# Four unread products in the last merge of each half of the delta rule, and first loads and splits in another order

## The chip, the core and the metric

The kernel runs on one core of a Trainium2 chip. The metric is the device time of one execution in microseconds (us). TensorE (PE in the profile; PEld is its loading of weights) multiplies, VectorE (DVE), ScalarE (ACT) and GpSimd (POOL) work on the elements, and SyncE (SP) issues most of the loads. Each engine runs its own instructions in order and waits for the others on semaphores.

## What is computed

Two transformer layers (a gated delta-rule mixer, then an mLSTM mixer, each with a squared-ReLU MLP) and a modulated block with retention and attention, over 528 tokens (16 meta and 512 input) of 1024 features, all in float32. The part that matters here is the chunked delta rule of the first layer, of 16 value heads:

```
a = where(strict, einsum(k_beta, k) * decay, 0)
sol = triangular_solve(a + eye, rhs, lower, unit_diagonal)     # chunk by chunk
v_new = u - w @ state;  o = q_dec @ state + attn @ v_new
state = state * last + k_dec^T @ v_new
```

and the very first step, `rms_norm(h, attn_norm[0])` ahead of the first projection.

## The kernel before

**Projections.** Weights come in half blocks of 128x2048 values (1 MB), one per `load` on SP's queue, into `raw`. ACT rounds each into `whi` (`act_split`, L322), DVE takes the rest into `wlo` (`dve_split`, L329), and `pe_hb` (L306) multiplies three terms, whi*xhi, whi*xlo and wlo*xhi, over two pieces of 264 tokens. A full block of two tiles is 96 matmuls. `whi` and `wlo` have two slots: block n+2 is split once TensorE is done with block n.

**The start.** SP issues `par` (the parameters, 139 KB), half block 0 (the delta rule's gates, one tile), `ident` (64 KB) and half block 1. ACT's queue issues the tokens `h` in four parts of two tiles each, with a semaphore for each (`x_in0` to `x_in3`). `par` and `ident` raise one semaphore, `in`; ACT, DVE and TensorE wait until it shows both (`IN_FIRST` = 2*16). Then ACT makes for each of the eight tiles of tokens `xa_hi` (L390, times the norm's weight) and the squares `n_sq` (L391), and splits half block 0 after the fourth tile and half block 1 after the eighth. DVE makes `xa_lo` (L397) behind each `xa_hi`, with its splits in the same places. GpSimd adds up the squares of tiles 0 to 6 (`pool_norm`, L381). TensorE multiplies the gates' block (`pe_hb` waits per tile for `norm_lo`), then half block 1; between the two tiles of that it sums the squares over the features (`pe_norm_sums`, L357), and inside the second tile it spreads the roots (`pe_norm_rows`, L366).

**The delta rule.** `pe_gdn` runs ten halves (five chunks of 106 tokens, eight heads each), each written out, with two groups x of four heads. A half turns v and k, multiplies by the state, runs a projection block in the first six halves (`z_block`; in the later ones sums of squares, L1027, stand in some of its places), then three merges l = 0, 1, 2 of the triangular inverse. In a merge TensorE turns `g_U` (L1107, not in merge 0), ACT copies it to `g_TV` (L1239), TensorE multiplies (L1117) into banks 0 and 4, ACT copies to `g_B1` (L1243), TensorE multiplies (L1127) into banks 2 and 6, and DVE puts the result into `g_U` (L1404, in the last merge L1406). Merges 0 and 1 work on 106x106 tiles, merge 2 on 64x64 and 42x64. Behind the merges come L1141 (needs `g_U`), the next products of k and q (L1009, L1019), the output (L1153, L1154) and the state (L1159). Between its merge work DVE also makes the small inverses of a later half (L1341, L1345, L1353). All these products are float32, of which the profile has two records each; those of L1107 have one.

Of the kernel before, what the change touches and what calls it, by code (L numbers as in the profile page):

```python
# [11 lines left out]
ACT = mybir.ActivationFunctionType  # L12


P = 128
D = 1024
KT = D // P
# [102 lines left out]
def build_program(nc, A, out):  # L120
    with ExitStack() as ctx:
# [142 lines left out]
        SHIFTED = [(0, N_META - 4, SH), (1, N_META - 4 + SH, SH)]  # L264
        SHIFT_COLS = slice(N_META - 4, N_META)

        IN_ALL = (2 + 2 + 3 + 2 + 6) * 16
        IN_FIRST = 2 * 16

        def fixed_wait(eng):  # L270

# [89 lines left out]
        def pe_norm_rows(pe, turn, pieces, to=6):  # L361

            chunks, size = token_chunks(pieces)
            pe.wait_ge(S("norm_rstd"), turn + 1)
            for n, (bank, a, _) in enumerate(chunks):
                mm = pe.matmul(ps[:, to + bank, a:a + size], stat[0:size, n:n + 1].to_broadcast([size, P]), ident[0:size, 0:size],  # L366
                               start=True, stop=True)
            mm.then_inc(S("norm_all"), 1)

        def pe_norm(pe, turn, pieces, sq=n_sq, to=6):  # L370

# [339 lines left out]
        def pe_gdn_in(pe):  # L711
            pe.sem_inc(S("head_all"), 2)

            def project(i, s, during=None, between=None):
                pe_hb(pe, gdn_hb(i, s), xa_hi, xa_lo, FULL, "conv_x", i * 4 + 2 * s, during=during, between=between)

            def sums(i, s, ahead=0):

                for c in range(2):
                    n = 2 * s + c - ahead  # L720
                    pe_head_sums(pe, i * 4 + (n + 1), i * 2, n, 2 * GQK, l2_sq, c, FULL)

            pe_hb(pe, HalfBlock(HB_GDN_GATES), xa_hi, xa_lo, FULL, "conv_x", 0, tiles=1, per_k=("norm_lo", 0), at_=4)
            pe_hb(pe, gdn_hb(0, 0), xa_hi, xa_lo, FULL, "conv_x", 0, between=lambda: pe_norm_sums(pe, 0, FULL),
                  during=((1, KT // 2), lambda: pe_norm_rows(pe, 0, FULL)))
            project(0, 1)
            pe.wait_ge(S("gates_z"), 2)
            sums(0, 0)
            with pe.Fori(1, HALF_IN) as i:
                project(i, 0)  # L730
                sums(i, 1, ahead=4)
                project(i, 1)
                sums(i, 0)
            pe_gdn_gates(pe)
            project(HALF_IN, 0)
            sums(HALF_IN, 1, ahead=4)
            project(HALF_IN, 1, during=((1, KT // 2), lambda: pe_l2_rows(pe)))
            for i in range(HALF_IN + 1, 2 * HALF_IN):
                for s in range(2):
                    project(i, s, between=lambda: pe_l2_tiles(pe, i, s, 0))  # L740
                    pe_l2_tiles(pe, i, s, 1)
# [227 lines left out]
        def groups_of(t):  # L969

            return [(x, 2 * (t % 2) + x) for x in range(2)]
# [30 lines left out]
        def pe_gdn(pe, join):  # L1002
# [49 lines left out]
            def half(t):  # L1052
# [40 lines left out]
                for l in range(MERGES):  # L1093
                    first, second = (slice(0, LOW), slice(LOW, CH)) if l == 2 else (slice(0, CH), slice(0, CH))
                    n, m = first.stop, second.stop - second.start
                    if l:
                        for x, g in groups_of(t):
                            pe.wait_ge(S("g_Uup"), 2 * MERGES * t + 2 * (l - 1) + x + 1)
                            if l == 1:
                                if z < N_Z:  # L1100
                                    pe.wait_ge(S("z_ev"), 2 + nth(z, x))
                                elif t < HALVES - 1:
                                    pe.wait_ge(S("g_A"), nth(t + 1, x))
                                else:
                                    pe.wait_ge(S("head_st"), 16 + 8)
                            for q in range(4):
                                mm = pe.transpose(ps[first, 4 * x + 1, q * CH:q * CH + n], g_U[first, 4 * x + q, first], ident[first, first])  # L1107
                            mm.then_inc(S("g_uT"), 1)
                    for x, g in groups_of(t):
                        if l:  # L1110
                            pe.wait_ge(S("g_T"), 4 * t + 2 * (l - 1) + x + 1)
                        else:
                            pe.wait_ge(S("g_exp"), 2 * t + 2)
                            if t < CHUNK_END:
                                pe.wait_ge(S("g_kd"), nth(t, x))
                        for q in range(4):
                            mm = pe.matmul(ps[second, 4 * x, q * CH:q * CH + n], g_AT[t % 2][first, 4 * x + q, second], g_TV[first, 4 * x + q, first],  # L1117
                                           start=True, stop=True)
                        mm.then_inc(S("g_P"), 1)
                    for x, g in groups_of(t):  # L1120
                        pe.wait_ge(S("g_Pc"), 2 * MERGES * t + 2 * l + x + 1)
                        if l == 0:
                            pe.wait_ge(S("qk_decayed"), nth(t, x))
                            if z < N_Z:
                                pe.wait_ge(S("z_ev"), 2 + nth(z, x))
                        for q in range(4):
                            mm = pe.matmul(ps[first, 4 * x + 2, q * CH:q * CH + m], g_B1[second, 4 * x + q, first], g_U[second, 4 * x + q, second],  # L1127
                                           start=True, stop=True)
                        mm.then_inc(S("g_XU"), 1)
                    if l == 0 and t == HALVES - 1:  # L1130
                        roots_rows()
                    if (t, l) in SUMS_IN:
                        for x in range(2):
                            if l == 0:
                                pe.wait_ge(S("g_A"), nth(t + 1, x))
                            sums(SUMS_IN[t, l], x)
# [1782 lines left out]
        def _(sp):  # L2919
# [5 lines left out]
            def load_at(n):  # L2925
# [2 lines left out]
                    out, m = divmod(n - HB_GDN_OUT, N_Z)  # L2928
                    index = HB_GDN_OUT + m // 4 * 8 + out * 4 + m % 4
                load(1 if ONE_RAW <= n < ONE_RAW_END else n % 2, index, n % 2)  # L2930
            sp.dma_start(par[:, :], A["params"]).then_inc(S("in"), 16)
            load(0, 0)
            sp.dma_start(ident[:, :], A["ident"]).then_inc(S("in"), 16)
            load(1, 1)
            with sp.Fori(1, (HB_GDN_OUT + 1) // 2) as i:
                for s in range(2):
                    sp.wait_ge(S("w_lo"), i * 2 + (s - 1))
# [40 lines left out]
        def _(act):  # L2978
# [4 lines left out]
            act.sem_inc(S("conv_x"), 2)  # L2983
            act.sem_inc(S("in_ev"), 2)
            act.sem_inc(S("ctx_ev"), 2)
            act.wait_ge(S("in"), IN_FIRST)
            for k in range(KT):
                act.wait_ge(S(f"x_in{k // 2}"), 16)
                act_squares(act, 0, h, FULL, tiles=(k,), scaled=lambda k: prm("attn_norm0", k))
                if k == KT // 2 - 1:  # L2990
                    act_split(act, HalfBlock(0))
            act_split(act, HalfBlock(1))
            for step in [
                lambda: (act_split(act, HalfBlock(2)), act_norm_stats(act, 0, FULL), act_gdn_in(act)),
                lambda: (act_gdn(act), act_gdn_out(act),
# [23 lines left out]
        @block.vector  # L3019
        def _(dve):  # L3020
            st = Stages(dve, "DVE")
            dve.wait_ge(S("in"), IN_FIRST)
            for k in range(KT):
                dve_scaled_low(dve, 0, h, FULL, lambda k: prm("attn_norm0", k), (k,))
                if k == KT // 2 - 1:
                    dve_split(dve, HalfBlock(0))
            dve_split(dve, HalfBlock(1))
            for step in [
                lambda: dve_gdn_in(dve),
# [21 lines left out]
        @block.tensor  # L3051
        def _(pe):
            st = Stages(pe, "PE")
            pe.wait_ge(S("set"), 2)
            pe.wait_ge(S("in"), IN_FIRST)
            for step in [
                lambda: pe_gdn_in(pe),
                lambda: (pe_gdn(pe, st.join),
                         pe_two_layers(pe, 2, HB_MLP0, 4, FULL, norm=1, sums=1),
                         pe_mls_in(pe),  # L3060
                         pe_mls(pe),
                         pe_mls_rows(pe),
                         pe_mls_out(pe),
                         pe_two_layers(pe, 6, HB_MLP1, 4, LATE, norm=3, sums=3, squared=("out_ev", KT + 2)),
                         pe_b2_in(pe)),
                lambda: pe_ret(pe),
                lambda: pe_att(pe),
                lambda: (pe_b2_out(pe),
                         pe.wait_ge(S("shift_lo"), 2),
                         pe_two_layers(pe, 10, HB_MLP2, 4, LATE, norm=6, peel=True, sums=6, squared=("out_ev", 2 * KT + 2), up=SHIFTED),  # L3070
                         pe_norm(pe, 7, LATE)),
            ]:
                step()
                st.end(join=st.n > 0)
# [138 lines left out]
```

## Time and profile before

| | us |
|---|---|
| median of 3 runs | 2564.32 (2562.88 to 2564.44) |
| the profiled execution, its own time | 2567.58 |
| its span | 2565.5 |
| PE busy in the span | 2460.6 (96%) |
| DVE busy | 1427.1 (56%) |
| ACT busy | 837.7 (33%) |
| mean granted TensorE clock | 0.975 |

The span runs from the first to the last instruction; the profiled execution's own time is 2.1 us longer. Clocks are shares of 2.4 GHz; 0.5 is 1.2 GHz. In a timeline row stand start, duration, engine, line and operation, and in brackets the idle time before it and what ended it. The duration of several pipelined matmuls holds the tail of the last one, so the next row can start before it ends.

### The profile page before, as it was taken

How to read it: one execution, taken by the hardware profiler on the slowest of the kernel's cores; microseconds unless marked ns; L12 is line 12 of the kernel's file. 1: busy time of each engine (PE TensorE's matmuls, PEld its weight loads, DVE VectorE, ACT ScalarE, POOL GpSimd, SP SyncE). 2: the span in 40 equal slices, each digit the busy share in tenths (PEclk: the TensorE clock that was granted, in tenths of full speed). 3: DMA queues.
4: the chain of work that ended last, by engine and by line, in shares of the span. 5: the costliest groups of instructions: out<-in, count | busy, mean ns of one | idle time of the engine just before them, and what ended most of it. 6: DMA issues, size and time to landing. Idle time of an engine off the chain costs nothing.

```text
span 2565.5 us, 41100 instructions
## 1 busy us (share of the span) xinstructions
PE 2460.6 (96%) x17237; PEld 2235.8 (87%) x17237; DVE 1427.1 (56%) x1958; ACT 837.7 (33%) x1196; POOL 262.5 (10%) x203
## 2 busy tenths in 40 slices
PE   6999999999999999999998999999999899999998
PEld 6999999998999999999987888888997446988996
DVE  6778665654553443552475666767366564544443
ACT  4433443544332221322223322224323353322332
POOL 2000223323100000010021000002012101000001
PEclk9999999988999999999998999999999999999999
DMA  3212433334322222221201444543311001222221
GB/s 136 82 69 80 120 91 90 75 74 162 117 83 83 99 82 92 88 100 67 81 1 66 149 161 166 180 155 140 107 64 36 17 1 38 89 87 99 98 83 66
DMA packets 93885, 235.70 MB, mean 92 GB/s; under 512 B 60074, under 2 KB 61700, under 8 KB 69556
## 3 DMA queue, kind: packets, MB, share of 16 engines
q1 hardware_dynamic: 88208, 201.40, 23.6%
q10 hardware_dynamic: 5540, 32.30, 3.5%
q8 instruction: 107, 1.75, 0.3%
q14 instruction: 30, 0.25, 0.0%
HBM read 222.00 MB, written 11.67 MB: 91 GB/s over the span
## 4 chain that ended last, share of the span: by engine, by line
PE 87%; DVE 8%; ACT 3%; issue 2%; DMA 1%; ACTq 0%; DVEq 0%; SPq 0%
PE ps L306 68%; PE ps L1127 1%; PE ps L1141 1%; PE ps L310 1%; PE ps L1117 1%; PE ps L2762 1%; PE ps L2780 1%; PE ps L2770 1%; DVE c_DA L2027 1%; PE ps L1153 1%; PE ps L1154 1%; ACT whi L322 1%; DVE g_tmp L1341 1%; PE ps L1159 1%; PE ps L1075 1%
## 5 line engine op out<-in xcount | busy, mean ns | idle before, releaser
L306 PE MATMUL ps<-xa_hi,whi 128*128 128x264 f32 (+2 forms) x2944 | 654.6, 297 | 31.2 <-DVE wlo L329 19.9
L306 PE MATMUL ps<-xa_lo,whi 128*128 128x264 f32 (+2 forms) x2944 | 650.1, 295 | 0.0
L306 PE MATMUL ps<-xa_hi,wlo 128*128 128x264 f32 (+2 forms) x2944 | 649.2, 295 | 0.0
L306 PEld LDWEIGHTS ps<-xa_hi,whi 128*128 128x128 f32 x2944 | 469.0, 190 | 49.0 <-DVE wlo L329 22.1
L322 ACT ACTIVATE whi<-raw 128x2048 fp32r<-128x2048 f32 x161 | 307.4, 1909 | 564.5 <-PE ps L306 551.3
L306 PEld LDWEIGHTS ps<-xa_lo,whi 128*128 128x128 f32 x2944 | 468.2, 190 | 11.0
L306 PEld LDWEIGHTS ps<-xa_hi,wlo 128*128 128x128 f32 x2944 | 467.5, 190 | 10.9
L329 DVE TENSOR_TENSOR wlo<-raw,whi 128x2048 fp32r<-128x2048 f32 x161 | 370.2, 2299 | 185.6 <-ACT whi L322 183.0
L306 PE MATMUL ps<-xb_lo,whi 128*128 128x264 f32 (+1 forms) x1280 | 384.4, 341 | 0.0
L306 PE MATMUL ps<-xb_hi,whi 128*128 128x264 f32 (+1 forms) x1280 | 382.4, 339 | 1.8 <-DVEq L248 1.5
L306 PE MATMUL ps<-xb_hi,wlo 128*128 128x264 f32 (+1 forms) x1280 | 382.6, 340 | 0.0
L306 PEld LDWEIGHTS ps<-xb_hi,whi 128*128 128x128 f32 x1280 | 220.2, 188 | 32.5 <-ACTq L248 2.4
L306 PEld LDWEIGHTS ps<-xb_lo,whi 128*128 128x128 f32 x1280 | 219.8, 188 | 27.8
L306 PEld LDWEIGHTS ps<-xb_hi,wlo 128*128 128x128 f32 x1280 | 220.0, 189 | 27.4
L381 POOL TENSOR_TENSOR n_sq<-n_sq 128x512 f32<-128x512 f32 (+1 forms) x42 | 75.1, 1788 | 1250.4 <-ACT n_sq L391 1248.3
L690 DVE TENSOR_TENSOR h<-ps,h 128x528 f32<-128x528 f32 (+1 forms) x88 | 61.2, 697 | 176.7 <-PE ps L306 175.5
L620 ACT ACTIVATE xb_hi<-m_y 128x528 fp32r<-128x528 f32 (+1 forms) x64 | 40.9, 639 | 279.9 <-DVE m_y L667 279.9
L692 DVE SCALAR_TENSOR_TENSOR h<-ps,b_mod,h 128x512 f32<-128x512 f32 x40 | 30.0, 750 | 113.1 <-PE ps L306 113.1
L864 DVE SCALAR_TENSOR_TENSOR conv_acc<-conv_in,par,conv_acc 128x528 f32<-128x528 f32 x96 | 73.8, 769 | 7.3 <-DVE conv_acc L861 0.2
L664 DVE SCALAR_TENSOR_TENSOR m_act<-ps,rstd 128x528 f32<-128x528 f32 (+1 forms) x64 | 44.5, 696 | 50.5 <-PE ps L306 48.7
L670 DVE TENSOR_TENSOR xb_lo<-m_y,xb_hi 128x528 fp32r<-128x528 f32 (+1 forms) x64 | 44.8, 700 | 45.2 <-ACT xb_hi L620 45.2
L614 ACT ACTIVATE m_y<-m_act 128x512 f32<-128x512 f32 x32 | 23.2, 724 | 115.9 <-DVE m_act L652 115.9
(423 smaller groups left out, 2847.4 us busy)
## 6 DMA issues: line engine op xcount, KB each, us to landing
raw<-weights SPq DMA_DIRECT2D x161, 1024.0 KB, 4.8
mod_w<-weights_mod ACTq DMA_DIRECT2D x24, 1024.0 KB, 4.8
g_EC<-scr_g SPq DMA_DIRECT2D x10, 424.0 KB, 5.1
scr_z<-z_st SPq DMA_DIRECT2D x16, 264.0 KB, 5.0
g_D<-scr_g SPq DMA_DIRECT2D x10, 371.0 KB, 5.0
scr_a<-g_AT SPq DMA_DIRECT2D x10, 318.0 KB
h<-x_in ACTq DMA_DIRECT2D x4, 528.0 KB, 8.1
z_b<-scr_z SPq DMA_DIRECT2D x1, 2112.0 KB
```

What stands on the lines that cost most here:

```text
L306: mm = pe.matmul(ps[:, at_ + step * c + bank, 0:tn], w[:, hb.slot, k, c * P:(c + 1) * P], x[:, k, t0:t0 + tn], start=(k == 0 and n == 0), ...
L310: mm = pe.matmul(ps[:, 6 + c, 0:en], w[:, hb.slot, k, c * P:(c + 1) * P], (elo if n == 1 else ehi)[:, k, 0:en], start=(k == 0 and n == 0), ...
L322: act.activation(whi[:, hb.slot], raw[:, hb.raw_slot], ACT.Copy).then_inc(S("w_hi"), 1)
L329: dve.tensor_tensor(wlo[:, hb.slot], raw[:, hb.raw_slot], whi[:, hb.slot].bitcast(F32), ALU.subtract).then_inc(S("w_lo"), 1)
L381: pool.tensor_tensor(flat(sq[:, 0], pieces), flat(sq[:, 0], pieces), flat(sq[:, k], pieces), ALU.add)\
L620: act.activation(flat(xb_hi[:, t], pieces), flat(m_y[:, c], pieces), ACT.Copy).then_inc(S("two_hi"), 1)
L664: dve.scalar_tensor_tensor(cols(m_act[:, c], pieces), pair(c, pieces), 0.0, cols(rstd, pieces), ALU.max, ALU.mult)\
L670: dve.tensor_tensor(flat(xb_lo[:, t], pieces), flat(m_y[:, c], pieces), flat(xb_hi[:, t], pieces).bitcast(F32), ALU.subtract).then_inc(S(" ...
L690: ins = dve.tensor_tensor(x, pair(c, pieces), x, ALU.add)
L692: ins = dve.scalar_tensor_tensor(x, pair(c, pieces), scale(2 * j + c), x, ALU.mult, ALU.add)
L864: ins = dve.scalar_tensor_tensor(conv_acc[:, c, :], x, w, conv_acc[:, c, :], ALU.mult, ALU.add)
L1075: mm = pe.matmul(ps[0:CH, 4 * x + 3, q * P:(q + 1) * P], qkv[:, 8 + 2 * g + q // 2, c], g_S[:, 4 * g + q, :], start=True, stop=True)
```

## The change

1. `pe_keep(pe, n, bank)` multiplies the constant `ones` (128x128) by itself n times into the first 128 columns of a bank of `ps`. Nobody reads the result. In merge 2 of each half two of these products stand ahead of the turning of `g_U` (bank 0), and two between the products of L1117 and L1127 (bank 2): 40 products in all, with no wait of their own.
2. `par` gets a semaphore of its own. ACT and DVE wait for that at first, and no longer for `ident`. TensorE waits for `ident` only behind the gates' block. `ident` is issued behind half block 1.
3. ACT makes `xa_hi` of tiles 0 and 1, squares of tiles 0 and 1, splits half block 0, makes `xa_hi` of tiles 2 to 7, splits half block 1, and makes the squares of tiles 2 to 7. DVE makes `xa_lo` of tiles 0 and 1, splits half block 0, makes `xa_lo` of tiles 2 to 7 and splits half block 1.

```
-        IN_ALL = (2 + 2 + 3 + 2 + 6) * 16
-        IN_FIRST = 2 * 16
+        IN_ALL = (1 + 2 + 3 + 2 + 6) * 16
+        IN_FIRST = 1 * 16
+        def pe_keep(pe, n, bank):
+            for _ in range(n):
+                pe.matmul(ps[:, bank, 0:P], ones[:, :], ones[:, :], start=True, stop=True)
             pe_hb(pe, HalfBlock(HB_GDN_GATES), xa_hi, xa_lo, FULL, ...)
+            fixed_wait(pe)
...
                     n, m = first.stop, second.stop - second.start
+                    if l == 2:
+                        pe_keep(pe, 2, 0)
                     if l:
...
                         mm.then_inc(S("g_P"), 1)
+                    if l == 2:
+                        pe_keep(pe, 2, 2)
                     for x, g in groups_of(t):
                         pe.wait_ge(S("g_Pc"), 2 * MERGES * t + 2 * l + x + 1)
...
-            sp.dma_start(par[:, :], A["params"]).then_inc(S("in"), 16)
+            sp.dma_start(par[:, :], A["params"]).then_inc(S("par"), 16)
             load(0, 0)
+            load(1, 1)
             sp.dma_start(ident[:, :], A["ident"]).then_inc(S("in"), 16)
-            load(1, 1)
...
-            act.wait_ge(S("in"), IN_FIRST)
-            for k in range(KT):
-                act.wait_ge(S(f"x_in{k // 2}"), 16)
-                act_squares(act, 0, h, FULL, tiles=(k,), scaled=lambda k: prm("attn_norm0", k))
-                if k == KT // 2 - 1:
-                    act_split(act, HalfBlock(0))
+            act.wait_ge(S("par"), 16)
+            def high(tiles):
+                for k in tiles:
+                    act.wait_ge(S(f"x_in{k // 2}"), 16)
+                    act.activation(xa_hi[:, k], h[:, k], ACT.Copy, scale=prm("attn_norm0", k)).then_inc(S("norm_hi"), 1)
+            high(range(0, 2))
+            act_squares(act, 0, h, FULL, tiles=range(0, 2))
+            act_split(act, HalfBlock(0))
+            high(range(2, KT))
             act_split(act, HalfBlock(1))
+            act_squares(act, 0, h, FULL, tiles=range(2, KT))
...
-            dve.wait_ge(S("in"), IN_FIRST)
-            for k in range(KT):
-                dve_scaled_low(dve, 0, h, FULL, lambda k: prm("attn_norm0", k), (k,))
-                if k == KT // 2 - 1:
-                    dve_split(dve, HalfBlock(0))
+            dve.wait_ge(S("par"), 16)
+            dve_scaled_low(dve, 0, h, FULL, lambda k: prm("attn_norm0", k), range(0, 2))
+            dve_split(dve, HalfBlock(0))
+            dve_scaled_low(dve, 0, h, FULL, lambda k: prm("attn_norm0", k), range(2, KT))
             dve_split(dve, HalfBlock(1))
...
             pe.wait_ge(S("set"), 2)
-            pe.wait_ge(S("in"), IN_FIRST)
```

## Rows read from the trace of the kernel before

**Rows 1.** The page: clock in 40 slices of the span, and the chain by engine

```profile
PEclk9999999988999999999998999999999999999999
PE 87%; DVE 8%; ACT 3%; issue 2%; DMA 1%; ACTq 0%; DVEq 0%; SPq 0%
```

**Rows 2.** The chain of waits, first 60 us: start, duration, what

```profile
14.77 1.81 ACT whi L322
16.60 2.88 DVE wlo L329
27.65 6.14 PE ps L306 x48
```

**Rows 3.** DMA by short stretches of issue: KB, us from issue to landing

```profile
h<-x_in ACTq DMA_DIRECT2D x1, 528.0 KB, 4.1
...
raw<-weights SPq DMA_DIRECT2D x1, 1024.0 KB, 7.3
...
raw<-weights SPq DMA_DIRECT2D x1, 1024.0 KB, 11.6
h<-x_in ACTq DMA_DIRECT2D x1, 528.0 KB, 11.8
...
q1 hardware_dynamic: 150, 0.19, 15.3%
```

**Rows 4.** The timeline of the first 30 us, ACT and POOL

```profile
4.87 1.28 ACT L390 ACT_TABLE_LOAD   x1 [4.87 <-DMA h<-x_in]
10.03 0.73 ACT L390 ACTIVATE xa_hi<-h,par 128x528 fp32r<-128x528 f32 x1 [3.87 <-DMA ident<-ident]
10.67 0.63 ACT L391 ACTIVATE n_sq<-h 128x528 f32<-128x528 f32 x1
11.20 0.72 ACT L390 ACTIVATE xa_hi<-h,par 128x528 fp32r<-128x528 f32 x1
12.53 4.80 POOL L381 TENSOR_TENSOR n_sq<-n_sq 128x528 f32<-128x528 f32 x3 [10.48 <-ACT n_sq L391]
17.81 6.34 POOL L381 TENSOR_TENSOR n_sq<-n_sq 128x528 f32<-128x528 f32 x3 [0.47 <-ACT n_sq L391]
```

**Rows 5.** PE by stretches between merges 2: length, busy (x), clock, DMA, GB/s

```profile
306.50:343.37 36.87, 35.98 (x316) 0.95 0.36 84
343.37:378.60 35.23, 34.32 (x317) 1.00 0.36 88
378.60:417.05 38.45, 37.56 (x317) 0.91 0.33 81
...
490.63:519.27 28.64, 28.28 (x269) 0.94 0.39 89
...
607.50:624.00 16.50, 14.98 (x109) 0.79 0.47 170
```

**Rows 6.** The same by equal stretches, around merge 2 of two halves

```profile
305.00:310.00 5.00, 4.28 (x53) 0.99 0.32 48
...
340.00:345.00 5.00, 4.28 (x49) 1.00 0.07 23
```

**Rows 7.** The timeline of merge 2 in the first half, PE, then ACT

```profile
306.50 0.93 PE L1107 MATMUL ps<-ident,g_U 64*64 64x64 f32 x8 [0.62 <-DVE g_U L1404]
307.38 1.16 PE L1117 MATMUL ps<-g_TV,g_AT 64*42 64x64 f32 x16
308.48 1.18 PE L1127 MATMUL ps<-g_U,g_B 42*64 42x42 f32 x16
...
308.05 0.90 ACT L1243 ACTIVATE g_B<-ps 42x256 f32<-42x256 f32 x2 [0.21 <-PE ps L1117]
```

**Rows 8.** The timeline of merge 2 in later halves, PE

```profile
549.39 0.63 PE L1107 MATMUL ps<-ident,g_U 64*64 64x64 f32 x8
...
583.62 3.72 PE L1141 MATMUL ps<-g_VT,g_U 106*106 106x128 f32 x16 [1.52 <-DVE g_U L1406]
```

**Rows 9.** The chain of waits in the first half: four products of 128 columns

```profile
319.24 0.91 PE ps L1159 x8
```

## The prediction

> **What bounds the kernel now.** I read the page first: the chain of waits runs through TensorE for 87% of the span, and its clock is at full speed in nearly every slice but two ahead of the middle, slices 9 and 10, or 513 to 641 us [rows 1]. So two things can pay: TensorE starting its unbroken work earlier, and the delta rule (from about 295 to 619 us) running at the higher clock.
>
> For the start I read the chain [rows 2] and then the loads that feed it [rows 3] and the timeline [rows 4]. The reader is to see that TensorE's first product, at 19.5, waits for the split of half block 0 on DVE, that for the same split on ACT, and that for four pairs of `xa_hi` and squares, which begin at 10.03 because `ident` lands then, though the first tokens are there at 4.87.
>
> For the delta rule I cut TensorE's time from one merge 2 to the next [rows 5]. The first five stretches hold the same work (316 or 317 matmuls). Two of them have clock 1.00 and last 35.2 us (one is shown), one has 0.95 and lasts 36.87, two have 0.91 and last 38.4 (one is shown). A lower clock here means the lower of two levels, 1.2 instead of 2.4 GHz: (1 - 0.95) * 2 * 36.87 is about 3.5 us at it, (1 - 0.91) * 2 * 38.45 about 7. So the short stay costs 36.87 - 35.23 = 1.65 us, the long one 38.45 - 35.23 = 3.2 us. The four stretches that follow have 0.94, 0.89, 0.88 and 0.88 (the first is shown), the last 0.79 over 16.5 us: one short stay and four long ones. In all ten halves the clock stays low twice briefly and six times long: 2 * 1.65 + 6 * 3.2 = 22.5 us lost, if the later halves lose as the earlier ones. That is the most the clock can give back.
>
> **What stands ahead of a fall.** The 5 us around merge 2 of the first half have TensorE busy for 4.28 us with the clock falling at their end; those of the second half have the same 4.28 us busy, and there it stays at 1.00 [rows 6]. In both the engine works on merge 2, with 64x64 and 42x64 tiles [rows 7]. So the same work falls in eight halves and not in two: the condition is met narrowly, and some 128x128 products in just this place can change it. The Trainium skill (TensorE: Matmul & The Clock Gate, "Why this matters for your kernels") says that the clock drops after stretches in which TensorE stands idle between bursts, and advises to avoid those. The trace disagrees in that the engine is busy for 4.28 of 5 us ahead of this fall; by that rule the products would change no fall, which is the third rival below.
>
> **The start, step by step.**
> - `par` is ahead of half block 0 in SP's queue, and by 4.2 us that queue has moved 0.19 MB [rows 3] (the last row), more than its 0.14. The first tokens land at 0.74 + 4.1 = 4.8. So ACT's table load stays at 4.87 and ends at 6.15 [rows 4], and `xa_hi` starts there instead of 10.03: 3.9 us.
> - Ahead of split 0 stand two pairs instead of four. One pair takes 11.20 - 10.03 = 1.17 us, so two save 2.3. The split could start at 6.17 + 2.34 = 8.5; half block 0 lands at 1.19 + 7.3 = 8.5, just in time. Before it started at 14.77: 6.2 us.
> - On DVE split 0 took 2.88 us [rows 2] while GpSimd was adding. Now one add of 1.6 us (4.80 / 3) overlaps ACT's split, and I estimate 2.3 to 2.9, mostly the lower. TensorE starts at 8.5 + 1.9 + 2.3 + 0.1 = 12.8 instead of 19.5: 6.7 us.
> - Gates' block: from its start to the next block 8.1 us, of which some 0.5 are a wait for split 1. Now `xa_lo` of tiles 2 to 7: the last tokens land at 2.15 + 11.8 = 13.95, the last `xa_hi` ends at 15.2, ACT's split 1 (landed at 2.13 + 11.6 = 13.7) runs from 15.2 to 17.1, and DVE, without GpSimd beside it, is through by about 19.7 with split 1. TensorE reaches half block 1 at 12.8 + 7.6 = 20.4 instead of 27.65: 7.2 us.
> - What is late next: the squares of tiles 2 to 7 end only from 17.7 on, one each 0.53 us (11.20 - 10.67), so GpSimd's five adds left run from 17.7, at 1.6 us (4.80 / 3) to 2.1 (6.34 / 3) each [rows 4]: done between 25.7 and 28.3, middle 26.9. TensorE wants them at 20.4 + 6.1 = 26.5 [rows 2]. It waits 0.4 (bounds 0 and 1.8), and everything behind it on TensorE too: the second tile of the block, the roots, and DVE's first evictions.
> - `ident`, now behind half block 1, lands at about 14, ahead of TensorE's new wait at 20.4: nothing. With its cover gone it would cost what it is later than that. Half block 1 comes 64 KB earlier: nothing, ACT is not free before 15.2. The later loads wait for `w_lo` and move with the splits.
>
> Start: 7.2 - 0.4 = 6.8 us less, bounds 5.4 and 7.4. It is carried to the end, as all later work hangs on TensorE's order.
>
> **The forty products, as work.** The nearest row is that of four float32 products with 128 columns: 0.91 us [rows 9], so 0.228 each, 0.456 for a pair at the full clock; at the half clock twice that.
> - The first pair, halves 1 to 6: TensorE stands idle for 0.62 us there, waiting for DVE's `g_U` [rows 7]. 0.456 fits: nothing. Without that cover it costs 0.46 each.
> - The first pair, halves 7 and 8: no such idle time (the sums fill it) [rows 8]: about 0.45 each, 0.9.
> - The first pair, halves 9 and 10: only the first group is pushed, by 0.3, and the second waits for DVE anyway: 0.2 in all.
> - The second pair: ACT's first copy ends at 308.05 + 0.45 = 308.5, just as the product behind it starts (308.48), some 0.1 us behind the last one of L1117 [rows 7]. So 0.456 - 0.1 = 0.35 lies on the path, in nine halves: 3.2. In the ninth TensorE later waits 1.52 us for DVE [rows 8]: nothing.
>
> Sum 4.3 us. Below it could be 1 (DVE sets the end of more merges), above 9.1 (40 * 0.228, nothing hidden).
>
> **The forty products, as clock.** They bring back between 0 and 22.5 us. No row shows what share of the falls goes. Two halves without a fall beside eight with one say that the limit is near; against that, the first pair can come too early and the second too late for the place that decides. I take half: four of eight falls, 11.2 us.
>
> **Sum**, against the profiled execution's own 2567.6 us: - 6.8 + 4.3 - 11.2 = - 13.7, so 2553.9. That execution is 3.3 us above the median of the runs; from the median, 2564.3 - 13.7 = 2550.6 us.
>
> **Rivals.**
> 1. Seven or all eight falls go: - 6.8 + 4.3 - (19 to 22.5), 2539 to 2543. For it: each merge 2 gets 0.9 us of full-sized products against some 2 us of small ones. Against it: in the late halves DVE already makes TensorE wait [rows 8], and a faster TensorE would only wait more. 0.2.
> 2. The squares, moved behind both splits, are late: GpSimd's adds then go at 2.85 us or more beside DVE's splits, TensorE waits for the sums with all behind it, and the start gives back little: five adds of 2.85 end at 32, 5.5 us past 26.5, so the start brings 1.7 and the whole is 2564.3 - 1.7 + 4.3 - 11.2 = 2555.7. Against it: the mean of the slower three was 2.1. 0.05.
> 3. No fall goes, or one: the clock does not follow these products. 2564.3 - 6.8 + 4.3 = 2561.8, with one fall less 2558.6. For it: TensorE was already busy 4.28 of 5 us [rows 6], so filling 0.6 us changes little. 0.25.
> 4. Slower: the pairs run at the half clock and nothing hides them. 40 * 0.456 = 18.2 us more, no fall gone: 2564.3 - 6.8 + 18.2 = 2575.7. It decides for slower once the products cost over 6.8 + 5.1 = 11.9 us, or 0.30 each on the path. Against it: most falls come at the end of merge 2, behind the pairs. 0.04.
>
> The forecast itself (two to six falls gone) has 0.46.
>
> **How the numbers follow.** A change under 0.2% (5.1 us) is about what this kernel's measurement cannot tell from none, so faster is below 2559.2. The forecast, rivals 1 and 2, and the part of rival 3 in which one fall goes are there: 0.46 + 0.2 + 0.05 + 0.06 = 0.77. Within 0.2%: the rest of rival 3, 0.19. Slower: 0.04. The forecast's own range is 2544 to 2558. The range with the bounds of 1 to 9.1 for the work and 5.4 to 7.4 for the start: down to all falls but one gone with 4.3 of work, 2541; up to no fall gone, 2562.
>
> **What the profile of the changed kernel would show.** TensorE's first product at 12.8, half block 1 at 20.4, the sums of squares (L357's counterpart) at 26.5 to 27. No idle time ahead of the turning of `g_U` in merge 2 in the first halves, or 0.2. Stretches from merge to merge of 35.2 + 0.35 = 35.6 us where the clock stays at 1.00, and four or so low clocks in ten. What would make me wrong: as many low clocks as before (then the products only cost), a long wait for GpSimd's adds at the start, or unfallen stretches well above 35.6, which would say that the products cost more than the row of 0.91 says.

## The result: 0.17% faster, a third of what was forecast

| | before | changed |
|---|---|---|
| median of 20 runs, us | 2562.99 (2559.35 to 2567.51) | 2559.56 (2552.91 to 2563.73) |
| profiled execution, its own time | 2567.58 | 2562.71 |
| its span | 2565.5 | 2560.6 |
| clock over the span | 0.975 | 0.978 |

The ratio is 0.9983 (95% interval 0.9977 to 0.999), which makes 4.3 us less (the two medians lie 3.4 apart, the two means 4.1): a real difference but below the 0.2% that I had set as the limit of what can be told. Forecast were 13.7 us less.

**The start.** The chain of waits of the changed kernel, first 60 us (start, duration, what):

```profile
2.15 11.87 DMA h<-x_in
14.04 1.37 ACT xa_hi L3001 x2
15.40 1.80 ACT whi L322
17.20 0.54 ACT n_sq L396
...
17.81 2.91 POOL n_sq L386
...
20.85 1.33 POOL n_sq L386
...
22.32 1.33 POOL n_sq L386
...
23.79 3.22 POOL n_sq L386
...
27.14 1.30 POOL n_sq L386
...
28.58 2.01 PE ps L357 x24
...
33.63 1.32 PE ps L366 x12
34.98 0.72 DVE rstd L431
```

The roots (L366) stood at 38.62 and stand at 33.63: 5.0 us earlier, as does all that hangs on them. The chain no longer runs through `ident` and DVE's splits [rows 2, 4] but through ACT's split 1, the late squares and GpSimd's five adds. The timelines of TensorE and ACT show the first steps as forecast, then half block 1 (at 21.31, 6.3 us earlier than before and not 7.2), and the wait behind it:

```profile
12.94 0.81 PE L306 MATMUL ps<-xa_hi,whi 128*128 128x264 f32 x2 [12.94 <-DVE wlo L329]
...
17.50 0.65 PE L306 MATMUL ps<-xa_lo,whi 128*128 128x264 f32 x2
17.94 0.60 PE L306 MATMUL ps<-xa_hi,wlo 128*128 128x264 f32 x2
18.38 0.41 PE L306 MATMUL ps<-xa_hi,whi 128*128 128x264 f32 x2
...
21.31 0.41 PE L306 MATMUL ps<-xa_hi,whi 128*128 128x264 f32 x2
...
28.58 2.01 PE L357 MATMUL ps<-ones,n_sq 128*88 128x1 f32 x24 [1.26 <-POOL n_sq L386]
```

```profile
6.23 1.36 ACT L3001 ACTIVATE xa_hi<-h,par 128x528 fp32r<-128x528 f32 x2
...
8.65 1.91 ACT L322 ACTIVATE whi<-raw 128x2048 fp32r<-128x2048 f32 x1
```

The gates' block is 24 such pairs. In the changed kernel the first twelve follow each other at about 0.44 us and the rest at 0.24; in the kernel before only the first eight are that slow, from 19.54 to 23.21. So the block took 8.4 us where 7.6 were forecast. The profile grants the full clock in these 7 us (1.00 from 12.94 to 20.00), so what makes the first pairs slow stays open.

**The delta rule.** TensorE from merge 2 to merge 2, as in [rows 5] (length, busy, records, clock, DMA, GB/s):

```profile
301.61:340.64 39.03, 38.59 (x325) 0.91 0.35 79
340.64:376.47 35.83, 35.35 (x325) 1.00 0.37 87
376.47:413.95 37.48, 37.01 (x324) 0.95 0.32 83
...
488.99:518.78 29.79, 29.38 (x277) 0.94 0.38 86
518.78:546.82 28.04, 27.50 (x277) 1.00 0.37 73
```

Seven of ten halves have a low clock instead of eight, so hardly any fall is gone. But six of the seven stays are short (3.4 us: 0.94 or 0.95, and 0.92 in the last stretch, which is 22.33 us long) and one is long (6.8 us); before, two were short and six long. Time at the low clock in this part fell from 47.6 to 27.2 us in these two profiles; how much of that the products did is answered by the experiments below. In return the stretch without any fall is longer, 35.83 against 35.23 us. The timeline of merge 2 in the first half shows where:

```profile
300.83 0.63 PE L373 MATMUL ps<-ones 128*128 128x128 f32 x4
301.61 0.93 PE L1115 MATMUL ps<-ident,g_U 64*64 64x64 f32 x8 [0.15 <-DVE g_U L1414]
302.49 1.16 PE L1125 MATMUL ps<-g_TV,g_AT 64*42 64x64 f32 x16
303.58 0.71 PE L373 MATMUL ps<-ones 128*128 128x128 f32 x4
304.22 1.24 PE L1137 MATMUL ps<-g_U,g_B 42*64 42x42 f32 x16
```

The first pair sits in the idle time, of which 0.15 us are left of 0.62 [rows 7]. The second pair moves the product behind it from 308.48 - 307.38 = 1.10 us to 304.22 - 302.49 = 1.73 us behind L1117's counterpart: 0.63 us where I had counted 0.35.

### The profile page after: what moved, and what is told of

Same layout as the page of the kernel before. It is cut to its first block, busy times and chain, and to the rows that moved or that the text cites. A ratio compares the mean times of both kernels' runs of the same rounds, so it can differ in the third digit from the quotient of the medians.

```text
span 2560.6 us, 41260 instructions
## 1 busy us (share of the span) xinstructions
PE 2464.2 (96%) x17317; PEld 2237.9 (87%) x17317; DVE 1419.6 (55%) x1958; ACT 837.9 (33%) x1196; POOL 263.5 (10%) x203
## 4 chain that ended last, share of the span: by engine, by line
PE 87%; DVE 7%; ACT 3%; issue 2%; DMA 1%; POOL 0%; ACTq 0%; DVEq 0%; POOLq 0%; SPq 0%
PE ps L306 68%; PE ps L1137 1%; PE ps L1151 1%; PE ps L1125 1%; PE ps L310 1%; PE ps L2772 1%; PE ps L2790 1%; PE ps L2780 1%; DVE c_DA L2037 1%; PE ps L1164 1%; PE ps L1163 1%; ACT whi L322 1%; PE ps L1169 1%; DVE g_tmp L1351 1%; PE ps L1081 1%
## 5 line engine op out<-in xcount | busy, mean ns | idle before, releaser
L306 PEld LDWEIGHTS ps<-xb_hi,wlo 128*128 128x128 f32 x1280 | 220.0, 189 | 27.4
```

Of the source, the lines that this page charges most:

```text
L306: mm = pe.matmul(ps[:, at_ + step * c + bank, 0:tn], w[:, hb.slot, k, c * P:(c + 1) * P], x[:, k, t0:t0 + tn], start=(k == 0 and n == 0), ...
```

## The experiments

In every expectation "before" is the kernel before. Each execution leaves its span and its clock, so the time at the low clock can be had for each: 2 * (1 - clock) * span. Over 84 executions of the kernel before, the time rises by 0.40 us for each us at the low clock (a straight line fitted to them). There are 85 on record; one is left out, as its clock (0.93) is far from all others (0.974 to 0.981) while its time, 2565.07 us, is ordinary. With it the line would say 0.04, so the 0.40 rests on taking that reading for a false one. The clock is recorded to 0.001, which is 5 us of low-clock time in one execution. Below stand means over all executions of the same kernel, with their standard errors, and a last column that takes 0.40 of the low-clock time off, which leaves the work and the waits.

| kernel | executions | mean, us | at low clock, us | mean less 0.40 of it |
|---|---|---|---|---|
| before | 84 | 2563.1 (0.3) | 117 | 2516.3 |
| start alone (start_only, start_again) | 23 | 2558.8 (0.5) | 120 | 2510.8 |
| products alone (products_only) | 12 | 2565.6 (0.6) | 106 | 2523.2 |
| changed, both runs | 31 | 2559.0 (0.5) | 102 | 2518.2 |
| first_pair | 12 | 2556.2 (1.6) | 105 | 2514.2 |
| second_pair | 12 | 2566.1 (1.3) | 117 | 2519.3 |
| four ahead (first_four, four_again) | 11 | 2554.1 (1.0) | 97 | 2515.3 |
| first_six | 12 | 2559.8 (1.5) | 104 | 2518.2 |
| squares_early | 11 | 2560.1 (0.8) | 120 | 2512.1 |
| early_and_first | 11 | 2559.2 (1.5) | 108 | 2516.0 |

The last column is rough. Lines fitted within the other kernels have slopes from 0.28 to 0.63, and the column does not add up: against the start alone the first pair costs 3.4 in it, the second 8.5, and both together 7.4.

The profiles give the work of the delta rule more directly, one execution of each kernel. The next table has the length from the first turning of `g_U` in merge 2 to the tenth, how many times 3.4 us at the low clock lie in it (a long stay counts as two), and the length less 1.62 us for each (36.85 - 35.23, two stretches of start_only).

| kernel | length, us | times 3.4 us | less 1.62 for each |
|---|---|---|---|
| before | 301.0 | 12 | 281.6 |
| start_only, start_again | 296.5, 296.7 | 9, 9 | 281.9, 282.1 |
| squares_early | 297.6 | 10 | 281.4 |
| first_pair, early_and_first | 289.8, 291.6 | 4, 5 | 283.4, 283.5 |
| first_four, four_again | 293.9, 294.1 | 5, 5 | 285.8, 286.0 |
| first_six | 301.6 | 7 | 290.3 |
| second_single | 297.8 | 8 | 284.8 |
| second_pair | 297.9 | 7 | 286.6 |
| products_only | 298.5 | 6 | 288.8 |
| changed, changed_again | 300.1, 298.4 | 7, 6 | 288.7, 288.7 |

Here the terms do add up: the work is 281.4 to 282.1 us without products, some 1.6 more with the first pair, 4.8 more with the second, 6.9 more with both. And every profile with products has less low clock in this part than those without.

### The start without the products

```
-                    if l == 2:
-                        pe_keep(pe, 2, 0)
...
-                    if l == 2:
-                        pe_keep(pe, 2, 2)
```

> The changed kernel without its forty products; loads and splits as in it. Theory A (the start brings its 5.0 us, the products bring about as much clock as they cost): ratio 0.998, about 5 us less than before, and no different from the changed kernel by more than 2 us. Theory B (the products bring 5 us or more net and the start's gain is lost on the way): within 1 us of before. Theory C (the products cost net): 6 us or more less than before, faster than the changed kernel. In the trace: seven or eight low clocks in the delta rule, most of them long (6.8 us), DVE's copy of the roots at 35.0 instead of 40.0.

Median 2559.2, ratio 0.9986 (0.9976 to 0.9995): 3.6 us less, and no different from the changed kernel. The net worth of the products on this start is nothing, as theory A says. Its delta rule has seven low clocks, three short and four long, as expected: 37.6 us of low clock without any product, where the profile of the kernel before has 47.6. So about half of the 20.4 us between the two profiles above is there without the products. One expectation missed: DVE's copy of the roots starts at 36.53 and not at 35.0. The start itself brings 4.3 us in the mean and not 5.0, and the timeline of TensorE gives a reason: in this profile the wait for GpSimd is followed by a low clock, in which a pair of records takes 0.64 instead of 0.40 us.

```profile
28.62 2.01 PE L357 MATMUL ps<-ones,n_sq 128*88 128x1 f32 x24 [1.56 <-POOL n_sq L386]
...
30.82 0.40 PE L306 MATMUL ps<-xa_lo,whi 128*128 128x264 f32 x2
...
32.20 0.64 PE L306 MATMUL ps<-xa_hi,wlo 128*128 128x264 f32 x2
...
35.02 1.47 PE L366 MATMUL ps<-ident,stat 88*128 88x88 f32 x12
```

The roots stand at 35.02 here and not at 33.47 as in the same view of the changed kernel: 1.55 us lost again. The profiles of start_again, second_pair, second_single, first_four, four_again and first_six have a low clock at that place too; those of changed, changed_again, first_pair and products_only have none. It goes with the length of the wait ahead of the sums: waits of 1.22 to 1.26 us (changed, changed_again, first_pair) have no low clock behind them, waits of 1.38 to 1.76 (start_again, first_four, start_only, first_six) have 3.4 us, and waits of 2.30 to 2.70 (second_pair, second_single, four_again) have 6.8 us. The last kind, in second_pair, timeline and granted clock:

```profile
28.50 2.72 PE L357 MATMUL ps<-ones,n_sq 128*88 128x1 f32 x24 [2.30 <-POOL n_sq L386]
...
36.47 1.47 PE L366 MATMUL ps<-ident,stat 88*128 88x88 f32 x12
```

```profile
29.70:36.10 6.40, 6.40 (x34) 0.50 0.04 18
```

In these ten profiles nothing in the code of the start differs, so the length of the wait, and with it 3 us and more, varies from one execution to the next (1.51 in first_four, 2.70 in four_again, the same kernel).

### The products on the old start

```
+        def pe_keep(pe, n, bank):
...
+                    if l == 2:
+                        pe_keep(pe, 2, 0)
...
+                    if l == 2:
+                        pe_keep(pe, 2, 2)
```

> The kernel before with the forty products and its old start. Theory A: within 1.5 us of before: the low clock shrinks from 48 us to about 31 (8 us back) and the products cost 6 to 7. Theory B: 4 us or more less than before. Theory C: 2 us or more above before. Stretch from merge 2 to merge 2 at full clock about 35.8 us against 35.2.

Median 2566.18, ratio 1.0013 (1.0001 to 1.0024): 3.3 us above before, which is theory C's side. The stretch at full clock is 35.83 us, as expected. By the table: 6.9 us of work against 11 us less at the low clock, worth 4.4. So the forty products gain nothing on either start; on the new one they come out even (+ 0.2, error 0.7), on the old one they cost 2.5 (error 0.7). Why the clock gives back 18 us on the one and 11 on the other is open.

### The first pair alone

```
-                    if l == 2:
-                        pe_keep(pe, 2, 2)
```

> The changed kernel with only the pair ahead of the turning of g_U. It stands in idle time in six halves, so it costs about 1 us in all. If this pair is what shortens the low clock (short stays instead of long), about 2554 to 2556, less than the changed kernel by 4 us or so; if it changes no clock, as start_only or 1 us above. Merge 2 to merge 2 at full clock 35.2.

Median 2554.29, ratio 0.9981 (0.9965 to 0.9996), the runs far apart (2550.8 to 2567.5). Stretches, as before:

```profile
300.60:335.80 35.20, 34.77 (x321) 1.00 0.38 88
335.80:371.02 35.22, 34.77 (x320) 1.00 0.37 88
```

Without the pair (start_only):

```profile
302.14:340.51 38.37, 37.47 (x317) 0.91 0.34 81
340.51:375.74 35.23, 34.33 (x317) 1.00 0.36 88
```

35.2 us at full clock with it and without it: in the first six halves this pair costs nothing, as forecast. Time at the low clock fell by 15 us (error 2.8) against the start alone, so this pair alone moves the clock. In time it is 2.6 us in the mean (error 1.7), which is not clear of noise, though the median lies where the expectation had it.

### The second pair alone

```
-                    if l == 2:
-                        pe_keep(pe, 2, 0)
```

> The changed kernel with only the pair between the two products of merge 2. It costs 0.62 us in each of nine halves, 5.6 us. If this pair shortens the low clock, as the changed kernel or 1 us less; if not, some 5 us above start_only, about 2563. Merge 2 to merge 2 at full clock 35.8.

Median 2565.14, ratio 1.0016 (1.0004 to 1.0028): 7.3 us above the start alone in the mean, of which 5.6 were expected; the rest is only little above its error of 1.4 and stays unexplained (in its profile the roots stand at 36.47, 1.45 us later than in start_only, but whether its other executions do so is not known). Its time at the low clock over all executions, 117 us, is that of the start alone (120) within the error. Stretches:

```profile
378.47:417.45 38.98, 38.08 (x320) 0.91 0.32 80
342.65:378.47 35.82, 34.87 (x320) 1.00 0.37 86
```

0.6 us more in each. In its profile the delta rule has four stays, three of them long: 23.9 us at the low clock against 37.6 in start_only, and second_single has 27.4. The profiles and the means over all executions disagree here, so whether this pair moves the clock of the delta rule stays open. In time it buys nothing, and it costs most of the work.

### One product instead of two in the second place

```
-                        pe_keep(pe, 2, 2)
+                        pe_keep(pe, 1, 2)
```

It has no products in the first place either.

> One product instead of two between the products of merge 2, none ahead of the turning. If a product costs 0.228 us there and the change of tiles the rest of the 0.62, the stretch from merge 2 to merge 2 at full clock is 35.22 + 0.39 = 35.6; if there is no fixed part, 35.5.

```profile
342.22:377.84 35.62, 34.68 (x318) 1.00 0.36 87
```

35.62 us, as expected: 0.40 for one product, 0.61 for two. A product costs 0.21 here, and some 0.19 us come once. Going from one kind of tile to the other and back is the likely reason; no run separates it.

### Squares of two more tiles earlier

```
-            high(range(2, KT))
+            high(range(2, 4))
+            act_squares(act, 0, h, FULL, tiles=range(2, 4))
+            high(range(4, KT))
             act_split(act, HalfBlock(1))
-            act_squares(act, 0, h, FULL, tiles=range(2, KT))
+            act_squares(act, 0, h, FULL, tiles=range(4, KT))
```

It has the new start and no products.

> start_only with the squares of tiles 2 and 3 made right behind their high parts, ahead of split 1. If the late squares cost the start 1.3 us (TensorE's wait for GpSimd's fifth add), that wait goes and split 1 comes 0.3 us later: DVE's copy of the roots at 33.8 to 34.0 instead of 35.0, the whole about 1 us below start_only. If it was hidden, nothing changes.

Median 2559.6, ratio 0.9983 (0.9974 to 0.9992), no better than the start alone, and the expectation missed: DVE's copy of the roots starts at 36.90, not at 34. The wait for GpSimd is gone, but DVE is slow. Its timeline, and GpSimd's:

```profile
12.59 7.37 DVE L402 SCALAR_TENSOR_TENSOR xa_lo<-h,par,xa_hi 128x528 fp32r<-128x528 f32 x6
19.88 6.72 DVE L329 TENSOR_TENSOR wlo<-raw,whi 128x2048 fp32r<-128x2048 f32 x2
```

```profile
12.21 3.38 POOL L386 TENSOR_TENSOR n_sq<-n_sq 128x528 f32<-128x528 f32 x2 [2.28 <-ACT n_sq L396]
17.65 6.80 POOL L386 TENSOR_TENSOR n_sq<-n_sq 128x528 f32<-128x528 f32 x3 [2.06 <-ACT n_sq L396]
```

In the changed kernel the same rows of DVE were

```profile
12.80 4.16 DVE L402 SCALAR_TENSOR_TENSOR xa_lo<-h,par,xa_hi 128x528 fp32r<-128x528 f32 x6
17.24 2.29 DVE L329 TENSOR_TENSOR wlo<-raw,whi 128x2048 fp32r<-128x2048 f32 x1 [0.28 <-ACT whi L322]
```

With GpSimd beside it, six `xa_lo` take 7.37 us instead of 4.16, and split 1, through at 19.5 in the changed kernel, starts only at 19.88. Half block 1 begins at 23.38 instead of 21.31 on TensorE, 2.1 us later, and with the clock at 0.50 until about 26 its first six pairs follow at 0.44 us instead of 0.24, another 1.2. Together that is more than the wait of 1.26 that is gone. So the late squares are not only a loss: they keep GpSimd off while DVE is on the path. The Trainium skill (SBUF — State Buffer, "Who interferes with whom") says that an operation of DVE with two inputs in SBUF and one of GpSimd that reads SBUF exclude each other for their whole length. The trace agrees: in the changed kernel the two adds that fall on DVE's splits take 2.91 and 3.22 us, the others 1.3.

### Both together

squares_early with the first pair of products.

```
+                    if l == 2:
+                        pe_keep(pe, 2, 0)
```

> squares_early with the pair of products ahead of the turning of g_U and no other. Theory A (this pair costs about 1 us and takes away a third of the delta rule's low clock): 2 to 4 us below squares_early, about 2553 to 2555 in the median, the fastest of all. Theory B (first_pair's lower median was luck of its runs): as squares_early.

Median 2559.11, ratio 0.9978 (0.9965 to 0.9992). Not the fastest: 12 us less at the low clock than squares_early, as theory A has it, but the mean is only 0.9 us lower, with an error of 1.7. As to the time it does not tell the two theories apart.

### Four and six products in the first place

```
-                        pe_keep(pe, 2, 0)
+                        pe_keep(pe, 4, 0)
...
-                    if l == 2:
-                        pe_keep(pe, 2, 2)
```

and the same with 6.

> The changed kernel with four products ahead of the turning of g_U and none between the products of merge 2. 0.9 us of work against 0.8 us of idle time: 0.2 to 0.3 us more per half in six halves, 0.5 in four, some 3 us above first_pair. Theory A (place matters, count little): the low clock as with two, 2557 to 2559. Theory B (count matters): the low clock falls by another 15 us and pays for it, 2550 to 2555.

> The changed kernel itself, on one chip with the three that follow. Theory A (the first pair gives clock, the second only costs): 1 to 3 us above or below start_again, as its clock pays for its work, and 3 us or more above four_again. Mean time at the low clock about 102 us an execution, against 119 of start_again.

> No products at all, new start. 4 to 5 us below before; time at the low clock as before or a few us more. The measure of what the products do in the three others.

> Four products ahead of the turning of g_U, none later. If first_four's ratio of 0.9956 was more than luck: 3 to 6 us below start_again, with 20 us less at the low clock. If it was luck: within 2 us of start_again.

> Six products ahead of the turning, none later. 1.4 us of work against 0.8 of idle time: the stretch at full clock 35.9 instead of 35.45. If count still buys clock: another 10 us less at the low clock, time as four_again. If four already bought what can be had: some 5 us above four_again.

first_four: median 2554.38, ratio 0.9956 (0.994 to 0.9973). The four kernels on one chip: changed_again 2559.38, 0.9983 (0.9974 to 0.9992); start_again 2559.5, 0.9985 (0.9977 to 0.9994); four_again 2555.77, 0.9966 (0.9953 to 0.9979); first_six 2561.82, 0.9985 (0.9972 to 0.9998). Four in the first place have the lowest ratio and mean of all kernels, twice (in five and six executions; first_pair's median is as low), 4.7 us below the start alone in the mean (error 1.1) and 9 below before. Against the first pair alone they are 2.1 us lower with an error of 1.9, so four are not shown to be better than two. The clock met theory B only in part: 8 us less at it than with two, where 15 were expected. The stretches of first_four:

```profile
302.36:337.80 35.44, 35.03 (x325) 1.00 0.38 87
337.80:373.23 35.43, 35.03 (x325) 1.00 0.37 88
```

0.2 us more than with two, as the idle time is used up, while the low clock is down to 97 us. With six:

```profile
302.50:338.39 35.89, 35.41 (x330) 1.00 0.36 86
```

Six bring no more clock (104) and cost another 3 us of work by the last column, and 4.4 by the profiles; they are 5.7 us above four (error 1.8). The count does not pay beyond four. That the low clock is a little longer with six than with four is within the errors.

## Why the prediction was wrong

The sum was - 6.8 + 4.3 - 11.2 = - 13.7. What the runs show is about - 4.3 + 7.4 - 7.2 = - 4.1. Only the first of these terms and the whole are measured by themselves; the split of the other two hangs on the price of 0.40. What is sure is that work and clock together came to about nothing (+ 0.2, error 0.7) and not to - 6.9.

- **The start, up to TensorE's first product: right.** 12.94 us against 12.8, `xa_hi` at 6.23 against 6.15, split 0 at 8.65 against 8.5.
- **Half block 1: 0.9 us too early in my sum.** It stood at 21.31 and not at 20.4, as twelve pairs of the gates' block were slow and not eight. The term of 7.2 measured 6.3.
- **The squares' delay: the right mechanism, the wrong end of its bounds.** I took GpSimd's adds at the middle, done at 26.9; they were done at 28.4, above even my upper end of 28.3, since two of the five fell on splits of DVE. The wait was 1.26 us (1.56 in start_only), not 0.4, and I had not seen that a somewhat longer one is followed by a low clock of its own (1.55 us more). 6.3 - 1.3 is the 5.0 us of the changed kernel's profile; 4.3 in the mean, instead of 6.8.
- **The first pair as work: right in the first six halves**, 35.2 us unchanged.
- **The second pair as work: too small.** 0.62 us a half instead of 0.35. I let its first 0.1 us hide in a gap that is not there (its first product starts 1.09 us behind L1117's counterpart, where the next product started at 1.10 before), and left out a fixed part of 0.19 us. Together the term "as work" was 4.3 and is about 7.
- **The clock: the step that failed most in kind.** "I take half: four of eight falls" counts falls, and they did not go: eight became seven. Even the one that went is missing in start_only too, which has no products. What changed is how long the clock stays low, long stays becoming short. Between the two profiles that is 20.4 us less in the delta rule, which at my 0.48 us of time per us (1.65 for 3.4) would be 9.8, not far from 11.2; but half of it (47.6 to 37.6) is there with the start alone, and the profile of the kernel before was one of its longer executions (2567.58 against a mean of 2563.1). The products' own part is 37.6 to 27.2, 10.4 us or 5.0 of time. Over all executions it is 18 us less at 0.40, so 7.2. And I credited both pairs with it: first_pair shows it for the one in the idle time, while for the other the means show nothing and the profiles something.
- **The range.** I called it the range with the bounds of the work (1 to 9.1) and of the start (5.4 to 7.4), but its upper end of 2562 uses neither: 2564.3 - 5.4 + 9.1 is 2568.
- **Rivals.** By count of falls rival 3 came in: one is gone, and its price for that, 2558.6, is 1 us from the 2559.56 measured. Part of that is luck, since it had the start at 6.8 and the work at 4.3. Its mechanism, that the clock does not follow the products, is refuted: the stays became shorter. Rival 2's mechanism was there in part, at 1.26 us instead of 5.5.

## What to carry to other kernels

Unread products can only pay where TensorE waits anyway: in the idle time two of them cost some 1.6 us in all and took 12 to 15 us off the low clock, on a queue without a gap they cost their full length and 0.2 us more. The gain is small even so: four there brought 4.7 us of 2560, two none that is clear of noise, six none. When a step is moved off the path, price what hangs on it with its neighbours as they will then run: an add of 1.3 us is one of 3 us beside a split on DVE, and the wait at its end can cost the clock as well.

## What was not expected of the hardware

- One profile is not enough for a question of clock: the executions of one kernel differ by 15 us (before, 2553.2 to 2568.8 over 35 runs), and nearly all of that goes with the time at the low clock (over these 35 the two are correlated at 0.96).
- A us at the low clock cost 0.40 us over the executions of one kernel, and 0.48 in the stretches of the delta rule (1.65 us for 3.4). That part of it hides in waits elsewhere would explain the difference; it is not shown.
- Waits of TensorE of only 1.38 to 1.76 us, with single-column products behind them, were followed by 3.4 us at 1.2 GHz (start_only, from 31.3), those of 2.30 to 2.70 us by 6.8, and those of 1.22 to 1.26 us by none.
